# A two-block transformer kernel on one core: at two norm borders TensorE takes the sum of squares tile by tile, and VectorE adds no squares there

**Trace summary.** How to read it: one execution, slowest core, us unless ns; L and a number is a source line. 1 busy time by engine, 2 the same in 40 slices (tenths; PEclk the granted TensorE clock), 3 DMA queues, 4 the chain that set the end, 5 groups by cost and what they waited for, 6 DMA issues and landing times.

```text
span 3297.7 us, 35911 instructions
## 1 busy us (share of the span) xinstructions
PE 3038.8 (92%) x14122; PEld 2484.0 (75%) x14122; DVE 1791.7 (54%) x1786; ACT 1192.4 (36%) x1880; POOL 1051.9 (32%) x418
## 2 busy tenths in 40 slices
PE   5888889999989999999989999999988889998996
PEld 3666668888768888888767787788876677777785
DVE  4888863111352443444488545677745676666533
ACT  3666750000232111101153333677744345454511
POOL 3111124444434444444434233111223311121242
PEclk9999999999999999999999998999999999999998
DMA  2000021111211111111211312200021201000231
GB/s 100 20 26 33 26 90 45 51 45 51 93 30 50 45 51 49 47 51 45 64 42 48 122 58 67 77 20 20 20 89 33 83 26 33 26 26 26 77 109 64
DMA packets 42568, 171.60 MB, mean 52 GB/s; under 512 B 4464, under 2 KB 5488, under 8 KB 41392
## 3 DMA queue, kind: packets, MB, share of 16 engines
q1 hardware_dynamic: 32976, 119.89, 11.5%
q10 hardware_dynamic: 9440, 49.55, 3.8%
HBM read 143.73 MB, written 25.69 MB: 51 GB/s over the span
## 4 chain that ended last, share of the span: by engine, by line
PE 72%; DVE 11%; issue 11%; ACT 3%; POOL 1%; DMA 1%; SPq 0%; ACTq 0%; DVEq 0%; POOLq 0%
PE ps L489 44%; PE ps L1109 4%; PE ps L880 3%; PE aux L1008 3%; PE ps L943 3%; PE ps L670 2%; PE ps L992 2%; PE ob L1027 1%; DVE eb L1978 1%; PE ob L1030 1%; PE ob L1028 1%; PE aux L699 1%; PE ps L690 1%; PE aux L1010 1%; DVE pw_l L1825 1%
## 5 line engine op out<-in xcount | busy, mean ns | idle before, releaser
L437 POOL TENSOR_TENSOR wh<-raw,con 128x1024 fp32r<-128x1024 f32 x203 | 491.2, 2420 | 2183.5 <-PE ps L489 933.6
L439 POOL TENSOR_TENSOR wl<-raw,wh 128x1024 fp32r<-128x1024 f32 x203 | 552.6, 2722 | 15.9
L489 PE MATMUL ps<-hh,wh 128*128 128x512 f32 x1344 | 422.0, 396 | 25.2 <-POOL wl L439 15.2
L489 PE MATMUL ps<-hl,wh 128*128 128x512 f32 x1344 | 419.2, 393 | 0.0
L489 PE MATMUL ps<-hh,wl 128*128 128x512 f32 x1344 | 418.6, 393 | 0.0
L489 PEld LDWEIGHTS ps<-hh,wh 128*128 128x128 f32 x1344 | 255.3, 191 | 82.1 <-POOL wl L439 16.9
L489 PEld LDWEIGHTS ps<-hl,wh 128*128 128x128 f32 x1344 | 255.8, 190 | 53.9
L489 PEld LDWEIGHTS ps<-hh,wl 128*128 128x128 f32 x1344 | 255.6, 190 | 54.0
L1825 DVE TENSOR_TENSOR px_l<-px,px_h 128x512 fp32r<-128x512 f32 (+3 forms) x288 | 212.8, 741 | 96.8 <-ACT px_h L1658 94.7
L2080 DVE TENSOR_TENSOR y_t<-y_t,ps 128x1024 f32<-128x1024 f32 x120 | 146.5, 1221 | 172.9 <-PE ps L489 172.9
L1360 ACT ACTIVATE ff<-fr 128x1024 f32<-128x1024 f32 x32 | 33.9, 1061 | 553.7 <-DVE fr L2069 553.7
(11 more groups left out here) (431 smaller groups left out, 6561.5 us busy)
## 6 DMA issues: line engine op xcount, KB each, us to landing
raw<-wall SPq DMA_DIRECT2D x211, 512.0 KB, 3.5
spill_x<-x_t ACTq DMA_DIRECT2D x2, 4096.0 KB, 11.1
xold_t<-spill_x ACTq DMA_DIRECT2D x2, 4096.0 KB, 12.6
x_t<-xt SPq DMA_DIRECT2D x8, 512.0 KB, 9.8
spill_o<-op ACTq DMA_DIRECT2D x4, 1024.0 KB, 3.9
o_all<-spill_o ACTq DMA_DIRECT2D x2, 2048.0 KB, 11.1
x_t<-xt ACTq DMA_DIRECT2D x1, 4096.0 KB, 13.0
spill_out<-ot ACTq DMA_DIRECT2D x8, 512.0 KB, 2.6
```

What stands on the lines that cost most here:

```text
L437: pool.tensor_tensor(wh[:, s, :, :], raw[:, s, :, :], ones.unsqueeze(1).broadcast_to([P, KT, P]), ALU.mult).then_inc(w_high, 1)
L439: pool.tensor_tensor(wl[:, s, :, :], raw[:, s, :, :], wh[:, s, :, :].bitcast(F32), ALU.subtract).then_inc(w_split, 1)
L489: m = pe.matmul(ps[:, w, a:b], lw[:, sl, k, :], r[:, i, a:b], start=(i == 0 and j == 0), stop=(i == len(ks) - 1 and j == 2))
```

**Starting point.**

| What | Value |
|---|---|
| Median of 3 runs | 3302.24 us (3301.96 to 3305.71) |
| Profiled execution | 3299.52 us, of which 3297.7 us are the span from first to last instruction |
| PE busy | 3038.8 us, 92% |
| DVE busy | 1791.7 us, 54% |
| ACT busy | 1192.4 us, 36% |
| POOL busy | 1051.9 us, 32% |
| Mean granted TensorE clock | 0.973 |
| Squares added by DVE, line L1854 | 38 instructions, 77.2 us in all |
| Sum of squares over a tile, line L561, into `ob` | 16 matmuls from `acc`, 48 from `sq` |

**Reference program.**

```python
def rms_norm(x, g):
    var = jnp.mean(xf * xf, axis=-1, keepdims=True)
    return (xf * lax.rsqrt(var + EPS) * g)

x = x + rms_norm(mixed, g_post_mix[i])     # border 1: end of the mixer
h = rms_norm(x, g_pre_mlp[i])              #           start of the network
f = jnp.square(jax.nn.relu(h @ w_up[i])) @ w_down[i]
...
h = h + rms_norm_2(y @ w_out[i], norm_post[i])   # border 2: end of layer a
hn = rms_norm_2(h, norm_pre[i])                  #           start of layer b
proj = hn @ w_in_b[j]
```

**Modification.** At both borders VectorE no longer adds squares. TensorE multiplies the square of every tile by ones as it comes, the sum of tile k-1 standing ahead of the wait for tile k, and the last two ahead of tile 7 as before.

```diff
+        def tile_sum(k):
+            pe.wait_ge(sq_ready, t.sq_first + k + 1)
+            row_sums(sq[(t.sq_first + k) % 2], row_x, k == 0).then_inc(sq_used, 1)
+
...
+        def with_tile_sums(wait_tile):
+
+            def ready(k):
+                if k == 0:
+                    t.sq_first = t.take("sq", KT)
+                    t.take(sq_ready, KT)
+                else:
+                    tile_sum(k - 1)
+                if k == KT - 1:
+                    tile_sum(k)
+                wait_tile(k)
+            return ready
 
...
-        ready = with_late_sums(norm_tiles(KT), 4)
+        ready = with_tile_sums(norm_tiles(KT))
...
-        two_products(hh, hl, with_late_sums(norm_tiles(KT), 4))
+        two_products(hh, hl, with_tile_sums(norm_tiles(KT)))
...
         t.take(norm_ready, KT)
-        update(y_t, x_t, x_t, V_POST, low_part=low_part, squares=square_adder(KT, 4))
+        t.take("sq", KT)
+        update(y_t, x_t, x_t, V_POST, low_part=low_part)
         low_part(KT - 1)
...
             t.take(norm_ready, KT)
-            update(z_t, xold_t, x_t, gain, ready, low_part=b_low, squares=square_adder(KT, 4))
+            t.take("sq", KT)
+            update(z_t, xold_t, x_t, gain, ready, low_part=b_low)
             b_low(KT - 1)
```

**Effect.** Run time stayed within half a per cent, up by 0.20%.

Over 20 runs each, the changed kernel has a median of 3308.75 us (3302.77 to 3314.36), the kernel before 3301.94 us (3297.38 to 3307.5). The ratio is 1.0020, with a 95% interval of 1.0014 to 1.0026: slower by 6.6 us, between 4.6 and 8.6. The profiled execution took 3311.08 us, of which 3309.3 us are the span. The interval leaves out zero: the kernel is slower, by about 0.2%.

A forecast was written before the change was run, and what follows sets the result against it. VectorE was taken to bound tiles 2 to 4 of each border and TensorE the rest. Borders +4.75 us and clock -1.3 us gave +3.45 us on the 3302.24 us median: 3305.7 us, range 3301.5 to 3310.

The forecast's parts named there:

- What bounds a border: At the borders, VectorE sets the pace for tiles 2 to 4 alone, TensorE from there on.
- The price of a sum and the bill: At the borders, a sum costs 1.71 us, a period 4.48 us; +2.45 and +2.30 us, together +4.75 us.
- No square is late, no buffer holds TensorE: At the borders, squares come in time and the new buffer tie has 4 us spare; cost taken as nothing.
- The delay reaches the end: Behind the borders, a delay of TensorE's tile 7 delays all that follows by as much.
- The rival of a delay that is taken up later: Something else than TensorE bounds the stretch behind the border and absorbs the delay: 3302.2 us; chance 0.05.
- The clock behind the border, -1.3 us: At restarts behind both borders, lower-clock stages shorten to 4.0 us, giving back 1.3 us, between nothing and 2.6 us.
- slower by over 0.2%: For the whole kernel, a measured slowdown beyond 0.2%, 6.6 us; chance 0.15.
- The sum at the lower clock: Behind tile 0 at both borders, the first sum costs 3.4 us in place of 1.7: 3310.4 us; chance 0.07.
- The clock did not stay up in the wait of 3.79 us: Rival: the clock stays up behind both borders, saving 2.6 us each: 3301.7 us; chance 0.05.
- The cover holds: At the borders, added sums fall wholly into waits, giving back 5.5 us in all: 3296.7 us; chance 0.03.
- Theory A: TensorE alone paces the changed borders; sums' cost beyond filled waits reaches the end; lower-clock stages vary without sign.

The follow-up runs named there:

- e3: The changed kernel with the sums of the squares of tiles 0 to 2 left out at both borders, save 8 columns; 3294.39 us, ratio 0.9983.
- e4: The kernel before, VectorE's adds kept, with three more sums of constants on TensorE at each border; 3307.5 us, ratio 1.0020.
- e8: The changed kernel with one more sum ahead of each of tiles 1 to 7 at both borders; 3329.78 us, ratio 1.0088.
- e1: The changed kernel with border 2 put back as before, so the change is at border 1 alone; 3301.64 us, ratio 1.0003.
- e2: The kernel before with the change at border 2 alone, border 1 as before; 3304.82 us, ratio 1.0011.
- e5: The changed kernel with the squares at both borders rounded and summed in the one-pass float32 form; 3288.33 us, ratio 0.9968.

**Why the prediction was right, and where not.**

**What bounds a border.** Right. VectorE held tiles 2 to 4 and TensorE the rest. e3 shows the first (with VectorE's adds away and no full sums in their place the borders are 4.4 us shorter), e4 the second.

**The price of a sum and the bill.** Right: 1.71 us each, 4.48 us a period, +2.45 and +2.30 us forecast for the borders, +2.28 and +2.61 in the trace. At border 1 the difference from 2.45 is a tile 0 that was 0.2 us shorter; at border 2 it is the one that was 0.3 us longer. Both come from the stage at the lower clock that tile 0 lies in. The bill took tile 0 "as before"; the table of six profiles shows that in the kernel before its length cost nothing and after the change it counts in full.

**No square is late, no buffer holds TensorE.** Right in what it costs, nothing. The buffers do tie ScalarE and VectorE to TensorE's pace now, with waits of 2.38 us for ScalarE.

**The delay reaches the end.** Right as far as the runs can tell: e8 adds 23.9 us of sums and is 29.0 us above the kernel before, where 28.7 were expected. The rival of a delay that is taken up later finds no support.

**The clock behind the border, -1.3 us.** This is the term of the sum that failed, though the mechanism that it names was there. The same pair of matmuls, the eighth behind the restart, before (first two rows, borders 1 and 2) and after:

```profile
987.72 0.63 PE L489 MATMUL ps<-hl,wh 128*128 128x512 f32 x2
...
2575.12 0.61 PE L489 MATMUL ps<-hl,wh 128*128 128x512 f32 x2
```

```profile
988.92 0.62 PE L489 MATMUL ps<-hl,wh 128*128 128x512 f32 x2
...
2582.58 0.61 PE L489 MATMUL ps<-hl,wh 128*128 128x512 f32 x2
```

It comes 6.09 and 5.92 us behind the restart before, and 4.86 and 4.90 after: 1.2 and 1.0 us given back, more than the 1.3 us taken and inside the bounds. Nor was this one lucky execution. In the table's profiles the first pair at full clock comes 3.4 to 4.0 us behind the restart at all six borders with added sums, and 5.2 to 6.1 us at five of the six without (3.3 at border 2 of e1); the prediction had expected 4.0. What failed is that the term took this one stage for the whole account of the clock and put all other stages at nothing in the sum, with "each by up to 1.3 us either way" in the range alone. The stretches that begin with the shorter stages are 3.4 and 3.1 us longer in the profile after, so in it some 9 us were lost further on. In the medians the change costs 6.6 us where the borders account for 4.9: outside them it is 1.7 us more, with some 2 us either way, and not 1.3 us less. Without the term the forecast is 4.75 us above the median, inside the measured 4.6 to 8.6; with it, 3.45 us, it lies below that interval. The range held the measured time because it was widened for such restarts, and the "slower by over 0.2%" that the measurement touches had 0.15.

**The rivals.** The sum at the lower clock did not come about as a whole: tile 0 lasted from 4.8 to 5.1 us and the first sum followed at full clock at both borders. The clock did not stay up in the wait of 3.79 us. "The cover holds" asked for a sum of at most 0.87 us; the change loses with a sum at 1.71 us and wins with one at 0.45 us, and no run has a price between. That condition is for the whole gain. The sign changes higher: from tile 0 to the sum behind tile 4 the kernel before takes 20.4 us, and the changed one takes tile 0 (4.8 us) and four times 2.77 us and a sum, which is the same at a sum of about 1.1 us, an estimate from these rows.

**Open.** The measured 6.6 us are 1.7 us more than the 4.89 us of the two borders. The interval reaches down to 4.6, so this may be nothing; e1 and e2 add to 4.6, e4 gives 6.6. Theory A held that the stages at the lower clock show no sign of their own. The table does not bear that out for the last column: the stretch behind border 2 is 728.5 and 728.7 us long in the two profiles of the kernel before, and 730.9 to 731.7 in the four with added sums at either border, although nothing in it was changed. Three of these four agree within 0.1 us. The profile after has 6.1 us more at the lower clock there. But e3 has 729.1 us there and e5 728.9, so it is not the new order of work as such. Each is one execution, and what places these stages is not shown; nor is it whether the 3 us stand in the median.

**What to carry to other kernels.**

Work moved into another engine's waits is free only up to the room that is left once the first engine is quicker; here that was 0.87 us a tile, not the 1.65 us waits that the trace shows, and each sum cost 1.71. Before moving a sum onto TensorE, ask for its price: in the float32 form, at 1.71 us, the move lost 2.3 to 2.6 us a border, in the rounded form, at 0.45 us, it won about 3, and the cheaper form alone won more than the move. A wait can have a second use: here the waits for VectorE also took up what tile 0 lost to the lower clock. And a gain in one stage at the lower clock is not the account of the clock: compare all stretches, in more than one profile, before putting such a term on a median.

**What the runs showed that I had not expected.**

The same program's border stretches repeat within 0.04 us from one execution to another (39.51 and 39.47; 39.48 and 39.48), while the distance between the two borders differed by 5.7 us. Within them tile 0 did change, by 0.4 us at border 1 (4.94 and 4.54), and the waits behind it hid that.

The sums of squares that stand behind the outputs and at the other borders, never in sight as a bottleneck in the busy shares, were worth 12.7 us by the medians (14.5 by the two ratios, some 6 us either way) once they took 0.45 us in place of 1.71.
